# Expert rows of the last four tiles fetched by index in two parts, with the scratch cleared during attention

## What was changed

For tiles 5 to 8 the plain loads of `y_d` are replaced by indirect gathers of single rows, each in two parts. The early part, issued on GpSimd behind the scatters of experts 27, 28, 29 and 30 (one tile behind each), fetches rows whose expert is 0 to 25. The late part, issued behind the last scatter, fetches the others (experts 26 to 31 and overflow). Rows of the other part are given an index out of bounds and are left as they are. Two index lists are computed on VectorE at the start of the experts. The scratch is written with zeros once, during attention. Tiles 0 to 4 are loaded as before.

```diff
+E_LATE = 26
+T_EARLY = 5
...
+        y2_in = [(tile_in[t], tile_seen[t] + 32) for t in range(T_EARLY)]
+        y2_in += [(st_in[0], 64 + 64), (st_in[1], 64 + 64), (wp_in[0], 32 + 64), (wp_in[1], 32 + 64)]
...
             for b in range(3):
                 cache_in(b)
 
+            sp.wait_ge(zero_ready, 3)
+            sp.dma_start(y_d.rearrange("(p n) (q d) -> p (n q) d", p=P, d=256),
+                         zero[:, 0:256].unsqueeze(1).to_broadcast([P, 8 * TOK // P, 256])).then_inc(wo_in, 16)
+
...
             sp.wait_ge(over_end, 1)
-            for t in range(NT):
+            for t in range(T_EARLY):
                 sp.dma_start(y2[t], y_d[2 * P * t:2 * P * (t + 1), :].rearrange("(p q) d -> p q d", q=2)).then_inc(tile_in[t], 16)
...
+            def row_lists():
+
+                nt = NT - T_EARLY
+                late_e, late_r = view(nflat, 1424 + 4 * nt, nt, 2), view(nflat, 1424 + 6 * nt, nt, 2)
+                row = pairs[:, T_EARLY:NT, :, 0]
+                ts(late_e, r_if[:, T_EARLY:NT, :], float(E_LATE), float(SENT), ALU.is_ge, ALU.mult)
+                link(ts(late_r, r_rank[:, T_EARLY:NT, :], float(P), float(SENT), ALU.is_ge, ALU.mult))
+                link(tt(late_e, late_e, late_r, ALU.max))
+                link(ts(late_r, row, 2.0 * SENT, None, ALU.add))
+                link(stt(out=early_rows, in0=late_e, scalar=float(SENT), in1=row, op0=ALU.add, op1=ALU.add))
+                tt(late_rows, late_r, late_e, ALU.subtract).then_inc(gidx_ready, 1)
+
             expert_lower(0)
+            row_lists()
             overflow_table()
...
+            def rows_back(t, rows):
+                for q in range(2):
+                    pool.indirect_dma_start(out=y2[t][:, q, :], out_offset=None, in_=y_d,
+                                            in_offset=bass.IndirectOffsetOnAxis(ap=rows[:, t - T_EARLY, q:q + 1], axis=0),
+                                            bounds_check=2 * TOK - 1, oob_is_err=False).then_inc(y2_in[t][0], 16)
+
...
                     scatter(ysb[:, y % 3, :], heads[:, y, 0:1], y_out[y % 3])
+                    if y >= NE - (NT - T_EARLY) - 1 and y < NE - 1:
+                        if y == NE - (NT - T_EARLY) - 1:
+                            pool.wait_ge(gidx_ready, 2)
+                            pool.wait_ge(dn_done, y + 1)
+                            for s in range(3):
+                                pool.wait_ge(y_out[s], 16 * ((E_LATE - s + 2) // 3))
+                        rows_back(T_EARLY + y - (NE - (NT - T_EARLY) - 1), early_rows)
...
             nc.gpsimd.memset(pjunk[:, 2:3], 0.0).then_inc(over_end, 1)
+            for s in range(3):
+                pool.wait_ge(y_out[s], 16 * ((NE - s + 2) // 3))
+            for t in range(T_EARLY, NT):
+                rows_back(t, late_rows)
```

More of the change, by code:

```diff
@@ L251, in build @@
         gidx_o = ints(2 * NT + 3 * NE + 4, 1)
+        early_rows, late_rows = (nbuf_t[:, 1424 + 2 * (NT - T_EARLY) * q:1424 + 2 * (NT - T_EARLY) * (q + 1)].bitcast(I32)
+                                 .rearrange("p (t q) -> p t q", q=2) for q in range(2))
         entries = entry[:, :].rearrange("p (t q w) -> p t q w", t=NT, q=2)
@@ L599, in build @@
         wao_low = sem("late_w_rest")
-        wp_in = sems("w_pool_in", 2)
+        wp_in = sems("w_pool_or_result_rows_in", 2)
         pj_done = sem("proj_done")
@@ L615, in build @@
         pool_c = sem("pool_chain")
-        st_in = sems("pool_state_in", 2)
+        st_in = sems("pool_state_or_result_rows_in", 2)
         win_done = sem("windows_done")
@@ L638, in build @@
         sbi_in = sems("gate_b_in", 2)
-        wo_in = sem("w_out_in")
+        wo_in = sem("expert_rows_cleared_or_w_out_in")
         b6_done = sem("attn_out_done")
@@ L808, in _ @@
             load_wao(2)
+            sp.wait_ge(wo_in, 16)
             for c in range(2):
@@ L1359, in _ @@
             for t in range(1, NT, 2):
-                pe.wait_ge(tile_in[t], tile_seen[t] + 32)
+                pe.wait_ge(*y2_in[t])
                 for hf in range(2):
@@ L1688, in _ @@
             merged_upper(0)
-            act.wait_ge(wo_in, 16)
+            act.wait_ge(wo_in, 32)
             wout_upper(0)
@@ L2203, in combine @@
             def combine(t):
-                dve.wait_ge(tile_in[t], tile_seen[t] + 32)
+                dve.wait_ge(*y2_in[t])
                 link(tt(x2[:, t, :], y2[t][:, 0, :], x2[:, t, :], ALU.add))
@@ L2464, in _ @@
                 pool.wait_ge(h2_out[s], 16 * (NT // 2))
+            pool.wait_ge(wo_in, 16)
             pool.wait_ge(h2_last_out, 16)
```

## The computation

```python
xp = xp + yp                                   # token mixer
xp = xp + hier_moe(rms_norm(xp, norm_ffn_g[l]), ...)
y_prompt = rms_norm(xp[:, N_META:], norm_final_g)

def hier_moe(h, w_rg, b_rg, w_re, b_re, w_g, w_u, w_d):
    ...                                        # 1 group of 4, then 2 experts of its 8, per token
    top_v, top_i = lax.top_k(e_logits, EXPERT_TOPK)          # EXPERT_TOPK = 2
    ...
    act = jax.nn.silu(jnp.einsum('bnd,edf->bnef', h, w_g)) * jnp.einsum('bnd,edf->bnef', h, w_u)
    out = jnp.einsum('bnef,efd->bnd', act * comb.astype(act.dtype)[..., None], w_d)
    return out.astype(h.dtype)
```

## Where the time went without the edit

| | before |
|---|---|
| median of 3 runs | 1304.43 us |
| the profiled execution's own time | 1304.64 us |
| its span in the profile | 1302.8 us |
| busy share PE, DVE, ACT, POOL | 96%, 70%, 38%, 36% |
| granted TensorE clock, mean | 0.987 |
| HBM read, written | 137.86 MB, 39.21 MB |

### Its profile

One profiled execution on the slowest core, in us unless ns is written; L12 is line 12 of the kernel. 1 busy time (PEld: TensorE's weight loads), 2 busy tenths in 40 slices (PEclk: granted clock), 3 DMA queues, 4 the chain that ended last, 5 costly groups with the idle time before them and its releaser, 6 DMA issues.

```text
span 1302.8 us, 21329 instructions
## 1 busy us (share of the span) xinstructions
PE 1246.5 (96%) x7551; PEld 1086.7 (83%) x7551; DVE 916.7 (70%) x2177; ACT 499.1 (38%) x1084; POOL 465.3 (36%) x752
## 2 busy tenths in 40 slices
PE   6999999999989999998999999999999979998986
PEld 6999999999979999997777776999788858876752
DVE  5667888889899989854667765233665668777737
ACT  6554222222221113224665553100422247666634
POOL 5803586788883116643000010210021234433320
PEclk9999999999999999998999999999999989999998
DMA  7201322222213221103000231944221268999849
GB/s 265 73 29 56 103 54 79 41 77 47 65 53 119 87 69 56 30 1 103 1 1 17 69 101 36 325 139 152 113 82 55 76 249 315 348 349 334 311 166 385
DMA packets 79457, 163.85 MB, mean 126 GB/s; under 512 B 12417, under 2 KB 48081, under 8 KB 78209
## 3 DMA queue, kind: packets, MB, share of 16 engines
q1 hardware_dynamic: 64977, 128.84, 29.3%
q0 software_dynamic: 12656, 27.62, 6.3%
q10 hardware_dynamic: 1728, 6.10, 1.2%
HBM read 137.86 MB, written 39.21 MB: 136 GB/s over the span
## 4 chain that ended last, share of the span: by engine, by line
PE 77%; DMA 10%; POOL 5%; ACT 3%; DVE 3%; issue 1%; SPq 1%; POOLq 0%; ACTq 0%; DVEq 0%
PE bank L888 11%; PE bank L889 11%; PE bank L890 11%; PE bank L1101 4%; DMA region_w<-in_wd 4%; PE bank L1176 3%; PE bank L1083 3%; PE bank L1170 3%; PE bank L1019 3%; PE bank L1187 2%; PE bank L1188 2%; PE bank L1295 2%; PE bank L1189 2%; DMA region_q<-in_wd 2%; DMA region_q<-expert_rows_scratch 2%; PE bank L1172 2%
## 5 line engine op out<-in xcount | busy, mean ns | idle before, releaser
L1902 DVE MAX8 small<-region_kv 128x8 f32<-128x272 f32 (+4 forms) x241 | 190.1, 828 | 47.6 <-DVE region_kv L1907 47.5
L888 PE MATMUL bank<-h_hi,w_hi 128*128 128x384 f32 (+1 forms) x576 | 196.1, 340 | 0.0
L889 PE MATMUL bank<-h_lo,w_hi 128*128 128x384 f32 (+1 forms) x576 | 196.1, 340 | 0.0
L1907 DVE MATCH_REPLACE8 region_kv<-small,region_kv 128x272 f32<-128x272 f32 (+4 forms) x241 | 195.5, 818 | 0.0
L890 PE MATMUL bank<-h_hi,w_lo 128*128 128x384 f32 (+1 forms) x576 | 194.4, 338 | 0.0
L888 PE MATMUL bank<-w_hi,h_hi 128*128 128x256 f32 x448 | 128.8, 288 | 1.0 <-ACT region_q L1460 1.0
L2252 POOL TENSOR_TENSOR w_lo<-w_stage,w_hi 128x512 fp32r<-128x512 f32 x64 | 80.8, 1294 | 133.0 <-ACT w_hi L1399 132.9
L890 PE MATMUL bank<-w_hi,h_lo 128*128 128x256 f32 x448 | 125.9, 281 | 0.0
L889 PE MATMUL bank<-w_lo,h_hi 128*128 128x256 f32 x448 | 125.9, 281 | 0.0
L890 PEld LDWEIGHTS bank<-h_hi,w_lo 128*128 128x128 f32 x576 | 108.7, 189 | 0.0
L889 PEld LDWEIGHTS bank<-h_lo,w_hi 128*128 128x128 f32 x576 | 108.2, 188 | 0.6
(11 more groups left out here) (343 smaller groups left out, 3117.0 us busy)
## 6 DMA issues: line engine op xcount, KB each, us to landing
w_stage<-in_w_in SPq DMA_DIRECT2D x72, 256.0 KB, 3.3
region_kv<-in_xa SPq DMA_DIRECT2D x16, 512.0 KB, 5.6
region_q<-in_wg SPq DMA_DIRECT2D x12, 512.0 KB, 7.2
region_q<-in_wu SPq DMA_DIRECT2D x12, 512.0 KB, 18.2
region_q<-in_wd SPq DMA_DIRECT2D x12, 512.0 KB, 22.2
region_w<-in_wg SPq DMA_DIRECT2D x10, 512.0 KB, 6.6
region_w<-in_wu SPq DMA_DIRECT2D x10, 512.0 KB, 19.5
region_w<-in_wd SPq DMA_DIRECT2D x10, 512.0 KB, 22.9
```

The source lines that it names most:

```text
L888: mm(out, st_hi(k), mv_hi(k), start=(k == 0), stop=False)
L889: mm(out, st_hi(k), mv_lo(k), start=False, stop=False)
L1902: nc.vector.max(m8[:, q, :], x).then_inc(dve_c, 1)
L1907: nc.vector.match_replace(x, m8[:, q, :], x, TAKEN).then_inc(dve_c, 1)
```

## Expected

The end was taken as bound in turn by the last expert's scatter, the row loads behind it and VectorE. Terms 2.4 + 0.5 + 1.6 - 0.2 = 4.3 us later gave 1308.7 us, range 1305.8 to 1311.6.

## Timing with the edit

New time over old: 1.0031, so close to no change.

The changed kernel takes 1307.94 us (median of 20 runs, 1304.65 to 1310.83), the kernel before 1304.01 us in the 20 runs beside them (1302.16 to 1305.76). The ratio is 1.0031, with a 95% interval of 1.0025 to 1.0037: slower by 3.9 us.

The account below looks back on a forecast made before the run.

Parts of the forecast that it names:

- The four loads taken off the end are worth about 0.2 us: End of the kernel: tile 8, last to land, costs VectorE 0.24 us, so four tiles off the queue gain about that.
- Eight early gathers of 1.3 us each hold GpSimd: GpSimd behind experts 27 to 30: 1.00 us plus 0.30 us issue per gather puts the last scatter 2.4 us late.
- the landing time as a constant: Last expert's scatter: read as landing 5.09 us after its start, and only then can the loads start.
- Up to 1 MB of gathers ahead of it in the queue adds 0.5 us: GpSimd's queue at the last scatter: up to 1 MB of gathers ahead of it, 0.5 us added.
- The late gathers share the DMA engines with the five loads, 1.6 us: Behind the last scatter: eight late gathers move 0.8 MB, 1.9 us, of which tile 4 feels perhaps 1.6 us.
- VectorE set the end: End of the kernel: VectorE waits for tiles 2 and 4, then from 1280.20 works almost without a gap.
- The clearing and the lists cost nothing: Clearing writes in attention, where transfers are few, and six small VectorE operations at the experts' start: given nothing.
- the total of 4.3 us: Whole kernel: 2.4 + 0.5 + 1.6 - 0.2 = 4.3 us later, 1308.7 us; chance of slower 0.79.

## Looking back

### Why the prediction was right, and where its terms were not

The main cause of the 3.9 us: the early gathers put some 3.3 MB (5.02 - 1.68 MB in the traces) into GpSimd's one software queue while the last experts run, and the last scatter, on which every load of the end waits, lands behind them, 7.4 us after its start in place of 5.1. With the same gathers issued but moving no rows the kernel took 1304.45 us, against 1303.68 us for the kernel before beside it (a ratio of 1.0001, 0.9992 to 1.0010), where the changed kernel has 1.0031: the rows that they move are the cost. With only the half of them that stands farther from the end, it took 1303.01 us against 1303.62. What the runs do not separate is the order in the queue from the load on the DMA engines, as nearly all the traffic there is in this one queue; no run sent the last scatter through another queue.

The Trainium skill, DMA: Bandwidth & Descriptors, section SWDGE vs HWDGE vs iDMA, says that only one software queue is allocated and that each DMA engine takes turns between it and the hardware-fed ones. The traces agree as far as they reach: gathers and scatters all appear under q0. The Trainium skill's fit for a transfer issued by GpSimd (the same page, section Anatomy of one DMA) is 2.0 us and the bytes at 436 GB/s, by whose rate alone 5.02 MB would keep the queue busy for an estimated 11.5 us. Here they were spread over a window of 24 us, 0.21 MB per us, and the measurement decides.

Point by point:

- *The four loads taken off the end are worth about 0.2 us, as VectorE hardly waits once tile 4 is there.* Right. With five loads, no gathers and all the arithmetic kept, the kernel took 1303.39 us against 1303.62 us, a ratio of 1.0002 (0.9992 to 1.0011). This is why a change that removes 4 MB of loads cannot gain here.
- *Eight early gathers of 1.3 us each hold GpSimd, and the last scatter starts 2.4 us late.* Right in the start: 2.45 us later in the trace, measured from ScalarE's copy ahead of its scaling of expert 29's rows. But this start was worth little: with empty gathers the scatter started 2.42 us late and landed in 3.3 us and not 5.1, so that the loads began only 0.6 us later. In the kernel before, the scatter shared the queue and the engines with the one ahead of it and with a load (0.60 and 0.42 MB until it landed); sent later, it met neither (0.31 MB). The prediction took the landing time as a constant.
- *Up to 1 MB of gathers ahead of it in the queue adds 0.5 us.* This is the step that failed. Counted from the same copy, the loads began after 14.37 us with empty gathers (11.04 + 3.33) and after 18.50 us in the changed kernel (11.07 + 7.43): the bytes cost 4.1 us. The amount was about right. This is the queue in the changed kernel from the start of the last scatter to its landing, 1260.12 to 1267.55 us (packets, megabytes, share of 16 engines):

```profile
q0 software_dynamic: 539, 1.44, 53.2%
```

A scatter alone is 0.30 MB, so some 1.1 MB stood ahead of it; the load of the final gains, 0.41 MB, lay in the same stretch. Its price was wrong: 0.5 us for 1 MB is five times faster than the loads of the end, which the prediction itself read as two megabytes in 4.96 us, and the software queue is slower still: 1.44 MB in 7.43 us, 0.19 MB per us.

- *The late gathers share the DMA engines with the five loads, 1.6 us.* The amount was right (0.79 MB in the queue from 1268 to 1290 us, against 0.8), the time too large: 16.34 us from the first load to tile 4 in place of 15.55, 0.8 us; 0.9 us in the kernel without early gathers. That kernel as a whole took 1303.03 us against 1303.68 us, so not even this shows in the time. Nor is tile 4 what the changed kernel waits for last. The prediction let VectorE set the end; the chain of waits there runs through TensorE from tile 1 on, which came 8.17 us behind the first load, and 8.11 us before the change.
- *The clearing and the lists cost nothing.* Right, as far as can be measured: alone they gave 1302.74 us against 1303.68 us, a ratio of 0.9993 (0.9983 to 1.0003).

So the direction and the place were foreseen, but that the total of 4.3 us came near the measured 3.9 is luck: GpSimd's 2.4 and the queue's 0.5 were 0.6 and 4.1, and the sharing was half of its size, errors that cancel. By the traces the sum of the end is 5.1 us; the medians say 3.9. The difference is not explained; single executions reach the last experts up to 2.4 us apart, without any order by kernel.

It is not enough to move all the gathers away from the last scatter. With two tiles gathered behind the scatter of expert 27 and two behind that of expert 28, the last scatter found an empty queue (it landed in 4.1 us), and yet the kernel took 1308.30 us: TensorE stood still for about 5 us in expert 31. The stretch from ScalarE's copy to VectorE's last scaling was 12.88 us there. In the changed kernel it is 7.96 us, 7.09 before, and with empty gathers, none, or those of two tiles alone it is 7.10. These 0.9 us cost the changed kernel nothing more, as the rows of the last expert still lay ready 1.6 us before GpSimd came to them (an estimate: 1.5 us from the scaling to the scatter, as before). So moving these rows during the last experts seems to hold up TensorE too. How it does so stays open.

### What to carry to other kernels

A transfer taken off the end is worth only the wait that it ended: look at what the consumer waits for first, and by how much, before moving the rest. A queue that carries the last result is a poor place for work that is not needed first: take the bytes that will stand ahead of that result and price them at the rate that the trace shows for that queue, not at a guess. A late start on an engine and a late landing are different things, as a transfer that is sent later may meet less traffic.

### What the runs showed of the hardware

- An indirect DMA keeps GpSimd for 1.0 us and 0.3 us of issue whether it moves many rows or none; the rows of the last scatter had landed 3.3 to 7.4 us behind its start. The Trainium skill, Perfetto Trace Analysis, section DMA Instruction — SWDGE (GPSIMD), says that the profiler's end of such an instruction is the end of descriptor generation and not of the movement; these rows agree.
- A gather whose indices are all out of bounds still makes small packets: with empty gathers the software queue had 1883 packets for 1.61 MB from 1244 to 1264 us, in the kernel before 750 packets for 1.68 MB from 1245 to 1265 us. Of all packets there, 1512 were under 512 bytes, and 360 before.
- The software queue moved 0.21 to 0.25 MB per us when gathers of 4 KB rows followed each other (5.02 MB in 24 us, 3.44 MB in 14 us), the loads of the end 1 MB in 2.5 us.
- An indirect DMA behind others in the software queue lands late: the same scatter landed in 3.3 us with nothing else in the queue, in 4.1 us beside a load of 0.43 MB, and in 7.4 us beside that load with some 1.1 MB of the queue ahead of it.
- TensorE's shown ends can be off by far. In the kernel with paired gathers the products of expert 31 are shown as done at 1252.79 us and their semaphore rose at 1257.7 us. The Trainium skill, Perfetto Trace Analysis, section Summary: the profiler window per engine type, calls that end an estimate; this trace agrees.
